# First merge gate tile split in the input stage, an eighth half expert buffer, and another order within the expert turns

## The diff under test

- Input stage: gate tile 0 of branch 0 is loaded by itself into a new buffer `half_h`, rounded by ScalarE and subtracted by VectorE, four tiles ahead of the mLSTM output tiles.
- End of the RWKV stage: its product (48 matmuls) is issued after the last RWKV step; the merge's first turn skips it.
- The remainders of x stay where they are; the copies are gone. The up weights of the merge have places of their own over two buffers no longer used, and the first two are loaded in the last RWKV turn. The second output weight unit now waits for a later product.
- Expert stage: `half_h` is loaded during the merge's output as an eighth half; the first turn's loads go to other buffers at other moments; within a turn the fourth expert product comes ahead of the gathers for the next turn, and two down products ahead of the last gather.
- The program is built with `dynamic_dma_scratch_size=1024`.

```diff
+            half_h = sb("half_h", [P, SLOT], mix)
+            gate0_r, gate0_h = (rounded(f"gate0_{n}", [P, KD, P], "half_h", w) for n, w in (("rest", 0), ("high", 2048)))
+            up_raw = [placed(f"up_raw{n}", [P, 2048], n_)[:, :] for n, n_ in enumerate(("o_ml", "o_pool"))]
...
+                if t == V0 + 1:
+                    sp.dma_start(gate0_raw[:, :, :], A["w_gate"][0, :, :].rearrange("p (k n) -> p k n", k=KD)[:, :, 0:P]).then_inc(env["gate0_in"], 16)
...
+                if t == O0 - 4:
+                    act.wait_ge(env["gate0_in"], 16)
+                    fn(gate0_h[:, :, :], gate0_raw[:, :, :], ACT.Copy).then_inc(gate0_high, 1)
...
+                if t == O0 - 3:
+                    dve.wait_ge(gate0_high, 1)
+                    tt(gate0_r[:, :, :], gate0_raw[:, :, :], gate0_h[:, :, :], ALU.subtract).then_inc(gate0_rest, 1)
...
+            sp.wait_ge(q.sem, q.at("U10", N - 1))
+            sp.dma_start(env["up_raw"][0], A["w_up_rw"][0, :, :]).then_inc(env["merge_slots"][UP_SLOT[0]], 16)
+            sp.wait_ge(q.sem, q.at("U11", N - 1))
+            sp.dma_start(env["up_raw"][1], A["w_up_rw"][1, :, :]).then_inc(env["merge_slots"][UP_SLOT[1]], 16)
...
-            sp.wait_ge(xl_out, KD)
-            sp.dma_start(ring[:, UP_SLOT[0], 0:2048], A["w_up_rw"][0, :, :]).then_inc(env["merge_slots"][UP_SLOT[0]], 16)
...
+            pe.wait_ge(v.sem, v.at("s11", N - 1))
+            first = [(env["gate0_h"], x) for x in (lambda k: low[k], lambda k: x_h[:, k, :])] + [(env["gate0_r"], lambda k: x_h[:, k, :])]
+            for n, (weights, x) in enumerate(first):
+                for k in range(KD):
+                    mm(ps[:, 0, 0:T], weights[:, k, :], x(k), start=(n == k == 0), stop=(n == 2 and k == KD - 1))
...
-            act.wait_ge(q.sem, q.at("U11", N - 1))
-            for k in range(0, 10):
-                fn(x_new[:, k, :], low(k), ACT.Copy).then_inc(xl_out, 1)
...
-                    sp.wait_ge(q.sem, q.at(("G1", "U1", "G3")[u], N - 1))
+                    sp.wait_ge(q.sem, q.at(("G1", "G3", "G3")[u], N - 1))
...
+                if u == 8:
+                    load_half(sp, A, env, 3, 0, 1, env["half_h"], env["early_in"])
...
-            split_gate(0, 0)
+            act.sem_inc(wh, 1)
+            split_up(0, 0)
             for k in range(KH):
                 copy(r_h[:, k, :], rwx[:, k, 0:T]).then_inc(rh, 1)
-            split_up(0, 0)
...
-        first_gu, first_d = (extra, halves[0][1]), (halves[0][0], halves[1][1], halves[1][0], halves[2][1])
+        first_gu, first_d = (extra, env["half_h"]), (halves[0][0], halves[0][1], halves[1][0], halves[1][1])
...
                 sp.wait_ge(q.sem, q.at("u0", 0))
-                load_half(sp, A, env, 3, 0, 1)
                 load_half(sp, A, env, 4, 0, 0, first_d[0], first_in[1])
+                sp.wait_ge(slot[1][1], 16)
+                load_half(sp, A, env, 4, 0, 1, first_d[1])
                 sp.wait_ge(q.sem, q.at("u1", 0))
-                load_half(sp, A, env, 4, 0, 1)
                 load_half(sp, A, env, 5, 0, 0, first_d[2], first_in[2])
+                sp.wait_ge(slot[2][1], 16)
+                load_half(sp, A, env, 5, 0, 1, first_d[3])
                 sp.wait_ge(q.sem, q.at("u2", 0))
-                load_half(sp, A, env, 5, 0, 1)
                 load_half(sp, A, env, 2, 1, 0)
-                for free, n, u in (("u3", 0, 1), ("d0", 0, 0), ("d1", 1, 1), ("d2", 1, 0), ("d3", 2, 1)):
+                sp.wait_ge(slot[2][1], 32)
+                load_half(sp, A, env, 2, 1, 1)
+                for free, n, u in (("d0", 0, 0), ("d1", 0, 1), ("d2", 1, 0), ("d3", 1, 1)):
...
+                experts(3, i)
                 pe.wait_ge(v.sem, v.at("sel", i))
                 next_gather(0, i)
-                experts(3, i)
                 next_gather(1, i)
+                hidden(i)
                 next_gather(2, i)
-                hidden(i)
+                pe.wait_ge(a.sem, a.at("h", i))
+                down(0, i)
+                down(1, i)
                 next_gather(3, i)
-                pe.wait_ge(a.sem, a.at("h", i))
-                for n in range(4):
-                    down(n, i)
+                down(2, i)
+                down(3, i)
```

More of the change, by code:

```diff
@@ L179, in program @@
             x_h, x_l = rounded("x_high", [P, KD, T], "xn"), rounded("x_rest", [P, KD, T], "mrg")
-            x_new = rounded("x_rest_late", [P, KD, T], "o_ml")
+            sb("x_low_end", [P, T], mix)
+            half_h = sb("half_h", [P, SLOT], mix)
+            gate0_r, gate0_h = (rounded(f"gate0_{n}", [P, KD, P], "half_h", w) for n, w in (("rest", 0), ("high", 2048)))
+            gate0_raw = placed("gate0_raw", [P, KD, P], "half_h")
+            gate0_in = sem("gate0_in")
+            up_raw = [placed(f"up_raw{n}", [P, 2048], n_)[:, :] for n, n_ in enumerate(("o_ml", "o_pool"))]
+            up_rest = [rounded(f"up_rest{n}", [P, 2048], n_)[:, :] for n, n_ in enumerate(("o_ml", "o_pool"))]
+            low = []
             with ExitStack() as c:
@@ L186, in program @@
             cross = cross_places(locals())
+            early_in = sem("early_in")
             late = expert_places(locals())
@@ L258, in stage_front @@
         cp_out, qz_zero = sem("f_cpo"), sem("f_qz")
+        gate0_raw, gate0_h, gate0_r, gate0_high, gate0_rest = *(env[f"gate0_{n}"] for n in ("raw", "h", "r")), sem("f_g0h"), sem("f_g0l")
         stored, pool_out, scanned, shifted = sem("f_stored"), sem("f_poolout"), sem("f_inner"), sem("f_shifted")
@@ L951, in stage_rwkv @@
         half = sb("half", [P, 2 * KH])
-        env["sb"]("x_low_end", [P, T], ctx)
         lora, rstd = rwx[:, RWT - 1, 0:T], env["rstd"]
@@ L957, in stage_rwkv @@
         w_rest, high = rounded("r_rest", [P, 2, KD, P], "ring"), rounded("r_high", [P, KD, P], "ring", 4096)
-        x_h, x_old, x_new = env["x_h"], env["x_l"], env["x_new"]
+        x_h, x_old = env["x_h"], env["x_l"]
         x_l, x_le = rounded("rx_low", [P, KD - 1, T], "ring", 8192), rounded("rx_low_end", [P, T], "x_low_end")
-        low = lambda k: x_l[:, k, :] if k < KD - 1 else x_le[:, :]
+        low = env["low"]
+        low.extend([x_l[:, k, :] for k in range(KD - 1)] + [x_le[:, :]])
         scratch = whole[:, 8192 + (KD - 1) * T:4 * SLOT]
@@ L974, in stage_rwkv @@
         gate_slots, up_slots = env["gate_slots"], env["up_slots"]
-        xl_in, xl_out = sem("w_xlin"), sem("w_xlout")
+        xl_in = sem("w_xlin")
         wa_in, st_in, st_out, stp_out = sem("w_wa"), sem("w_stin"), sem("w_stout"), sem("w_stp")
@@ L1098, in filler @@
                         if t < 2 * KD:
-                            ins = mm(o, high[:, k, :], low(k) if t % 2 else x_h[:, k, :], start=(t == 0), stop=False)
+                            ins = mm(o, high[:, k, :], low[k] if t % 2 else x_h[:, k, :], start=(t == 0), stop=False)
                             if t == 2 * KD - 1:
@@ L1339, in _ @@
             for k in range(0, KD, 2):
-                fn(low(k), x_old[:, k, :], ACT.Copy).then_inc(xl_in, 1)
+                fn(low[k], x_old[:, k, :], ACT.Copy).then_inc(xl_in, 1)
             order = ["00", "01", "10", "11"]
@@ L1672, in _ @@
             for k in range(1, KD, 2):
-                nc.gpsimd.tensor_copy(low(k), x_old[:, k, :]).then_inc(xl_in, 1)
+                nc.gpsimd.tensor_copy(low[k], x_old[:, k, :]).then_inc(xl_in, 1)
             with pool.Fori(0, N) as i:
@@ L1698, in _ @@
                 g_.done(tt(m, m, gtmp[:, :], ALU.add), "m1")
-            pool.wait_ge(q.sem, q.at("U11", N - 1))
-            for k in range(10, KD):
-                nc.gpsimd.tensor_copy(x_new[:, k, :], low(k)).then_inc(xl_out, 1)
 def of_own_seq(x):
@@ L1757, in stage_merge @@
         gate, up = placed("gate", [P, 2, T], "work", 4096), placed("up", [P, 2, T], "work", 4672)
-        x_h, x_l, rstd = env["x_h"], env["x_new"], env["rstd"]
+        x_h, x_low, rstd = env["x_h"], env["low"], env["rstd"]
+        up_raw, up_rest = env["up_raw"], env["up_rest"]
         r_h = rounded("gr_high", [P, KH, T], "work", 5248)
@@ L1804, in up_cols @@
         def up_cols(t, n):
-            return t[:, UP_SLOT[n // 2 % 2], 0:2048].rearrange("p (k n) -> p k n", k=KH)[:, :, (n % 2) * P:(n % 2 + 1) * P]
+            return t[n // 2 % 2].rearrange("p (k n) -> p k n", k=KH)[:, :, (n % 2) * P:(n % 2 + 1) * P]
         def out_cols(t, j):
@@ L1829, in _ @@
         def _(sp):
-            sp.dma_start(ring[:, UP_SLOT[1], 0:2048], A["w_up_rw"][1, :, :]).then_inc(slots[UP_SLOT[1]], 16)
             with sp.Fori(1, N) as i:
@@ L1835, in _ @@
                     sp.wait_ge(q.sem, q.at(f"U{2 * s + 1}", i - 1))
-                    sp.dma_start(ring[:, UP_SLOT[s], 0:2048], tile(A["w_up_rw"], i * 2 + s)).then_inc(slots[UP_SLOT[s]], 16)
+                    sp.dma_start(up_raw[s], tile(A["w_up_rw"], i * 2 + s)).then_inc(slots[UP_SLOT[s]], 16)
             units = [A["w_out"][u, :, :] for u in range(8)] + [A[n][u, :, :] for n in ("w_xk", "w_xv", "w_xq") for u in range(2)]
@@ L1867, in _ @@
```

(47 more changed lines are left out.)

## What the kernel has to compute

```python
u = rmsnorm(x) @ w_in                       # columns: RWKV, mLSTM, pool, three gates
o_rw, o_ml, o_pool = rwkv7(u_rw), mlstm(u_ml), pool(u_pool)     # each 1024 wide
g = sigmoid(u_gate)                         # three blocks of 2048
merged = g[0]*(o_rw @ w_up_rwkv) + g[1]*(o_ml @ w_up_mlstm) + g[2]*(o_pool @ w_up_pool)
x = x + merged @ w_out
x = x + cross_attend(rmsnorm(x), mem_k, mem_v)
# top 1 of 4 groups, top 2 of its 8 experts; hidden width 256
x = x + hmoe(rmsnorm(x), w_r1, w_r2, w_g, w_u, w_d)
y = rmsnorm(x)
```

## Baseline

| | before |
|---|---|
| median of 3 runs | 1922.33 us (1920.36 to 1923.1) |
| the profiled execution's own time | 1919.89 us |
| its span in the profile | 1917.9 us |
| TensorE busy | 1738.2 us, 91% |
| VectorE, ScalarE busy | 47%, 32% |
| mean granted TensorE clock | 0.96 |
| DMA traffic | 408.98 MB, mean 213 GB/s |

### One profiled run, no edit

The page is one execution under the profiler, slowest core; times in us unless marked ns, Lnnn a source line. Parts: engine busy times, 40 slices in busy tenths (PEclk is TensorE's granted clock), DMA queues, the critical chain, the costliest instruction groups (busy, mean ns, idle before and its releaser), DMA issues. The chain is left out here.

```text
span 1917.9 us, 36764 instructions
## 1 busy us (share of the span) xinstructions
PE 1738.2 (91%) x14891; PEld 1432.6 (75%) x14891; DVE 908.9 (47%) x1610; ACT 604.6 (32%) x890; POOL 273.0 (14%) x286
## 2 busy tenths in 40 slices
PE   7999999999999999999998999999899867778775
PEld 7999899998787778778777999999686433344332
DVE  6553445555766576576656455555432222121213
ACT  5343323323334244333435333335342101110012
POOL 0550003112010100101010001950050000000002
PEclk9999999999999999999998999999998988898788
DMA  7445353444222223223215436345648999999995
GB/s 269 173 156 188 110 178 128 161 138 175 98 103 90 98 100 125 98 99 110 90 55 204 178 151 269 140 169 220 259 171 333 430 432 430 432 432 431 432 431 247
DMA packets 46600, 408.98 MB, mean 213 GB/s; under 512 B 6580, under 2 KB 8376, under 8 KB 16696
## 3 DMA queue, kind: packets, MB, share of 16 engines
q1 hardware_dynamic: 46520, 407.81, 54.2%
HBM read 396.62 MB, written 11.18 MB: 213 GB/s over the span
## 5 line engine op out<-in xcount | busy, mean ns | idle before, releaser
L385 PE MATMUL ps<-x_high,w_high 128*128 128x288 f32 x928 | 255.6, 302 | 10.7 <-ACT w_high L591 9.7
L386 PE MATMUL ps<-x_rest,w_high 128*128 128x288 f32 x928 | 251.3, 298 | 0.0
L385 PEld LDWEIGHTS ps<-x_high,w_high 128*128 128x128 f32 x928 | 175.6, 189 | 14.1 <-ACT w_high L591 11.4
L386 PEld LDWEIGHTS ps<-x_rest,w_high 128*128 128x128 f32 x928 | 175.7, 189 | 0.5
L547 ACT ACTIVATE w_high<-w_raw 128x2048 fp32r<-128x2048 f32 x57 | 109.2, 1915 | 153.2 <-DMA w_raw<-in_w_main 79.6
L1099 PE MATMUL ps<-x_high,r_high 128*128 128x288 f32 x512 | 145.8, 308 | 3.8 <-ACT r_high L1350 3.8
L658 DVE TENSOR_TENSOR w_rest<-w_raw,w_high 128x2048 fp32r<-128x2048 f32 x58 | 137.3, 2371 | 11.4 <-ACT w_high L547 11.3
L1099 PE MATMUL ps<-rx_low,r_high 128*128 128x288 f32 x480 | 134.7, 304 | 0.0
L390 PE MATMUL ps<-x_high,w_rest 128*128 128x288 f32 x928 | 132.1, 295 | 1.0 <-DVE w_rest L658 1.0
L390 PEld LDWEIGHTS ps<-x_high,w_rest 128*128 128x128 f32 x928 | 126.0, 188 | 1.2 <-DVE w_rest L658 1.2
L2549 PE MATMUL ps<-half_a,xg 128*32 128x512 f32 x240 | 72.9, 765 | 58.1 <-DMA half_b<-in_w_egu 52.1
(11 more groups left out here) (596 smaller groups left out, 3800.6 us busy)
## 6 DMA issues: line engine op xcount, KB each, us to landing
w_raw<-in_w_main SPq DMA_DIRECT2D x57, 1024.0 KB, 4.8
ring<-in_w_g SPq DMA_DIRECT2D x32, 1024.0 KB, 4.8
half_b<-in_w_egu SPq DMA_DIRECT2D x16, 2048.0 KB, 22.3
half_a<-in_w_egu SPq DMA_DIRECT2D x15, 2048.0 KB, 18.0
ring<-in_w_u SPq DMA_DIRECT2D x32, 512.0 KB, 4.3
ring<-in_w_gate SPq DMA_DIRECT2D x8, 2048.0 KB, 8.2
ring<-in_w_out SPq DMA_DIRECT2D x8, 2048.0 KB, 8.1
half_d<-in_w_egu SPq DMA_DIRECT2D x8, 2048.0 KB, 22.5
```

The costliest lines, as they stand in the source:

```text
L385: mm(o, high[:, t % 2, k, :], x_h[:, k, :], start=(k == 0), stop=False)
L386: ins = mm(o, high[:, t % 2, k, :], x_l[:, k, :], start=False, stop=False)
```

## Expected

It took TensorE's wait for ScalarE's gate split to bound the seam and the 431 GB/s queue the expert stage. Terms -6.8 - 3.9 + 0.5 = -10.2 gave 1912.1 us, range 1907.5 to 1917.5.

## Timing with the edit

The kernel needs nearly the same time, 0.18% less.

| | before | after |
|---|---|---|
| median of 20 runs | 1922.49 us (1919.71 to 1925.75) | 1918.64 us (1915.90 to 1923.21) |
| profiled execution: its own time, its span | 1919.89, 1917.9 us | 1916.55, 1914.4 us |

The ratio is 0.9982 with a 95% interval of 0.9975 to 0.9989: 3.85 us faster, where 10.2 were forecast. The time lies outside the range.

A forecast was written before the change was run, and what follows sets the result against it.

The forecast's parts named there:

- about 8.3 us leave the path: Seam between recurrent stage and merge: with the gate tile split early, its 48 matmuls fit into TensorE's 8.50 us wait.
- 1.5 of them back: Seam: 1.5 us lost because the up product must follow the recurrent output's splits, then its own weight's remainder.
- the other 6.8: Seam: net gain forecast between the recurrent stage and the merge, -6.8 us.
- about 6.5: Seam: time in us of the gate product's 48 matmuls at full clock, inside TensorE's wait.
- near 1020.2: Seam: forecast start, in us, of the up product behind the gate product.
- 3.9 us were forecast: Expert stage: gain from one half buffer (2.10 MB, 4.9 us) fewer in the saturated stretch, less 1 us for a gap.
- a gap in the first turn: Expert stage: queue just run dry before the next buffer release, as six halves bridge instead of seven; 1 us allowed.
- about 1486: Expert stage: time in us of the next buffer release under the new order, against 1488.59 before.
- 0.5 us were forecast: Input stage: cost of one more copy, subtraction and short-piece transfer, 0 to 1 us, 0.5 taken.
- The rival named for slower: Input stage weight stream held up some 5 us, first-turn dry gap costing 7 us over the gain; near 1924, slower 0.03.

## Afterwards

### Why the prediction was right about two places and wrong about the time

**The main cause.** The change brings two gains in the trace, 6.3 us at the seam and 4.0 us in the expert stage, and only the second reaches the end. The first is given back in the merge's output: TensorE waits 5.69 us there for GpSimd's sum of squares over the memory input (0.88 us before), and then runs for some 3 us at a granted clock of 0.50. Ahead of the wait TensorE is 6.3 us earlier than before, at the product on this sum 1.5 us (1222.91 against 1224.44), and at the next remainder matmuls 0.05 us (1229.18 against 1229.23). With the memory loaded right behind the second output weight unit the wait is gone, and the kernel took 1910.44 us, 11.4 below the kernel before; with half the sum left out, 1911.22. With the expert part undone, and so the seam part alone, it took 1922.10 against 1921.88.

**The step that failed.** The prediction wrote that "about 8.3 us leave the path" at the seam, took 1.5 of them back for what the next product waits for, and carried the other 6.8 to the end of the kernel. With the seam part alone none of them showed at the end (1922.10 us against 1921.88). The step that failed is this carrying over, a term for later waits that it put at nothing. It read the path only where the change acts. The next meeting of TensorE with a chain of its own was not looked at: the load of the memory input, 33 us of GpSimd's sum, then a product in the middle of the merge's output. In the trace before, TensorE waited 0.88 us for it, that is, this chain had no slack at all. It would have moved along with TensorE if its load had landed as much earlier as everything else.

The Trainium skill, in "Perfetto Trace Analysis", section "Optimization Strategy", says that the most contended engine can change along a kernel, and that one should find the gaps on the engine of interest and the instruction that ends each. The traces agree that such a gap is the place to look: the one at the memory sum stood in the trace before with 0.88 us, and was 5.69 after.

**What pinned it.** The change lets the second output weight unit wait for the fourth gate product rather than the second up product, because the remainders of x stay in its place. This was in the diff. Before, that unit was issued by 1156.7 us, some 19 us ahead of the memory; after, it is issued with the third unit at 1166 to 1167 us and stands in the queue ahead of x and of the memory. 2.10 MB at 431 GB/s is 4.9 us, and the memory took 20.6 us to land instead of 15.8. So the memory's load was issued 6.35 us earlier and GpSimd began 1.5 us earlier. That the sum is the limit was shown by two runs (memory earlier, sum halved); that this one unit makes the delay is read from the two traces and the arithmetic, and was not tried by itself.

**The size of the seam itself.** 6.8 us were forecast, 6.3 came at the first output product. Right in kind: the gate product took 6.7 us in the gap (1011.81 to 1018.47, "about 6.5" forecast), and the up product was held by the splits of the recurrent output, as forecast. The 1.5 us taken back for that came out at 2.4. The up product started 0.7 us later than forecast (1020.92 against "near 1020.2"), and its 16 first matmuls took 3.83 us (to 1024.75), where the pace of 0.133 us each gives 2.13: 1.7 us by the clock, for which nothing had been charged. TensorE's granted clock was low there in spite of the shorter idle time (0.55 from 1021 to 1024 us after 2.45 us of idle time, 0.50 before the change after 8.50). The prediction took the gate product to run at 0.50 before the change; that held for its first 16 matmuls only, as the clock was 0.96 from 1024 to 1027. 8.3 less 2.4 is 5.9, which is what the second gate product shows (1035.90 against 1030.02); where the other 0.4 us come from was not followed.

**The expert stage.** 3.9 us were forecast: 4.9 for a half block less in the saturated stretch, less 1 for a gap in the first turn. The stage took 4.0 us less, and with the expert part undone the kernel was 3.5 us slower than with it, taken from two medians that were not measured side by side (1922.10 and 1918.64). The next loads after the first turn were issued at 1486.06, forecast "about 1486", against 1488.59. The dry gap was smaller than the 1 us allowed: the busy share of the DMA engines was 0.94, 0.95, 1.02 and 0.80 in the four microseconds from 1486 on, some 0.3 us in all. The later turns stayed bound by transfers as forecast, at 430 GB/s. How much of the gain is the buffer's and how much the order's was not tried apart.

**The input stage.** 0.5 us were forecast for the extra load, copy and subtraction. The same matmuls of the last recurrent step start at 1009.17 before and at 1009.31 after: 0.14 us.

**The rival named for slower** (a held-up weight stream and a longer dry gap) did not show in either stage. The time fell outside the range because neither the sum nor the range had a term for a chain that meets TensorE later.

### What to carry to other kernels

Follow a gain from where it is made to the next point where another engine's chain meets the bottleneck engine, and read the wait there in the old profile. A short wait, as the 0.88 us here, means no slack: any gain made ahead of it is kept only if that chain starts as much earlier, and its start is often a load. When a change lets a load be issued later, look at what stands behind it in the same queue; here a 2 MB unit came to stand ahead of the memory input, which by the arithmetic is why the gain ahead of it was lost, and a new order of the loads, with nothing else changed, brought 7.5 us at that place.

### What the runs showed of the hardware

An idle TensorE cost more than its idle time, as its clock came back late. After the wait of 5.69 us in the merge's output the granted clock was 0.50 from 1223 to 1226 us and 0.98 from 1226 to 1230, and the product on the sum with the 32 matmuls behind it took 6.27 us, against 4.70 in the run without the wait: 1.6 us more. At the seam it was 0.50 from 1021 to 1024 us after 8.50 us of idle time, and still 0.55 in the same stretch after only 2.45 us. The 16 matmuls behind those two idle times took 4.00 us (1020.12 to 1024.12) and 3.83 us (1020.92 to 1024.75), where their later pace of 0.133 us gives 2.13.

GpSimd's squares of the same 128x256 shape took 0.61 us mostly, but five of them about 2.5 us in the kernel after, some 10 of the 33 us of the chain. Each of the five starts 0.2 to 0.4 us behind a two-input subtraction of VectorE (1192.20 behind 1192.04, 1198.70 behind 1198.44, 1205.14 behind 1204.84, 1211.59 behind 1211.24, 1218.03 behind 1217.64) and ends about half a microsecond behind it. The timeline of the last, VectorE and GpSimd:

```profile
1217.27 0.46 DVE L2080 TENSOR_TENSOR xn<-xn,ps 128x288 f32<-128x288 f32 x1 [3.60 <-PE ps L1903]
1217.64 2.46 DVE L2038 TENSOR_TENSOR gw_rest<-ring,gw_high 128x2048 fp32r<-128x2048 f32 x1
1218.03 2.54 POOL L2123 TENSOR_TENSOR square<-mem 128x256 f32<-128x256 f32 x1
1220.65 0.72 POOL L2125 TENSOR_TENSOR acc_m<-acc_m,square 128x256 f32<-128x256 f32 x1
```

The Trainium skill, in "SBUF — State Buffer", section "SBUF: two separate sides", states that VectorE operations with two inputs from that memory and GpSimd operations that read it share a pair of ports under an exclusive lock, whoever starts first. The trace agrees with a wait of this kind (2.54 us beside a subtraction of 2.46 us, 0.61 elsewhere). No run took the subtraction away, so this cause is argued and not shown.
